# Block 1: query heads turned before the last input product, one index sum on GpSimd, memory products in twelve pieces

**Trace summary.** One profiled execution on the slowest core, in us unless ns is written; L12 is line 12 of the kernel. 1 busy time (PEld: TensorE's weight loads), 2 busy tenths in 40 slices (PEclk: granted clock), 3 DMA queues, 4 the chain that ended last, 5 costly groups with the idle time before them and its releaser, 6 DMA issues.

```text
span 1552.6 us, 21682 instructions
## 1 busy us (share of the span) xinstructions
PE 1497.1 (96%) x8433; PEld 1264.8 (81%) x8433; DVE 1062.8 (68%) x1713; ACT 778.0 (50%) x1162; POOL 123.2 (8%) x98
## 2 busy tenths in 40 slices
PE   8999999999899999999999999999999999999997
PEld 5877888888677888878877988888788779888886
DVE  7777587667766787676345566878863555677777
ACT  4563544444554444434565344666545653446563
POOL 0130000000210000011022000000010320000000
PEclk9999999999999999999999999999999999999999
DMA  7534655656235655644614745556536147345551
GB/s 260 196 101 138 217 190 190 212 172 209 93 119 172 235 190 190 226 157 135 193 56 152 252 134 172 185 190 216 176 121 195 54 151 257 126 168 184 189 190 66
DMA packets 184429, 265.03 MB, mean 171 GB/s; under 512 B 7368, under 2 KB 139398, under 8 KB 184200
## 3 DMA queue, kind: packets, MB, share of 16 engines
q1 hardware_dynamic: 178712, 258.38, 50.2%
q10 hardware_dynamic: 5616, 5.26, 1.0%
HBM read 258.38 MB, written 5.24 MB: 170 GB/s over the span
## 4 chain that ended last, share of the span: by engine, by line
PE 77%; DVE 13%; ACT 4%; issue 3%; DVEq 2%; POOL 1%; ACTq 0%; POOLq 0%; DMA 0%; SPq 0%
PE psw L815 18%; PE psw L814 8%; PE psw L742 8%; PE psw L744 7%; PE psw L743 7%; DVE wlo L1735 5%; PE psa L742 4%; PE psa L744 4%; PE psa L743 4%; PE psa L876 3%; PE psa L874 3%; PE psa L926 2%; PE psw L898 2%; PE psa L943 1%; PE psw L818 1%
## 5 line engine op out<-in xcount | busy, mean ns | idle before, releaser
L1735 DVE TENSOR_TENSOR wlo<-raw,whi 128x2048 fp32r<-128x2048 f32 (+3 forms) x199 | 449.9, 2266 | 124.5 <-ACT whi L1347 124.1
L815 PE MATMUL psw<-xboth,whi 128*128 128x512 f32 x1344 | 464.7, 396 | 1.2 <-DVE wlo L1735 1.2
L1347 ACT ACTIVATE whi<-raw 128x2048 fp32r<-128x2048 f32 (+3 forms) x199 | 375.0, 1885 | 175.6 <-PE psw L744 91.3
L814 PE MATMUL psw<-xboth,wlo 128*128 128x256 f32 x1176 | 327.9, 279 | 0.0
L815 PEld LDWEIGHTS psw<-xboth,whi 128*128 128x128 f32 x1344 | 242.7, 188 | 49.1 <-DVE wlo L1735 2.3
L814 PEld LDWEIGHTS psw<-xboth,wlo 128*128 128x128 f32 x1176 | 221.7, 189 | 7.5
L742 PE MATMUL psw<-whi,xboth 128*128 128x512 f32 (+3 forms) x472 | 181.8, 385 | 6.4 <-DVE wlo L1735 5.3
L744 PE MATMUL psw<-whi,xboth 128*128 128x512 f32 (+3 forms) x472 | 178.8, 379 | 0.0
L743 PE MATMUL psw<-wlo,xboth 128*128 128x512 f32 (+3 forms) x472 | 178.6, 378 | 0.0
L1409 ACT ACTIVATE r<-psw 128x512 f32<-128x512 f32 x88 | 52.5, 596 | 174.7 <-PE psw L815 164.2
L742 PE MATMUL psa<-whi,rr 128*128 128x512 f32 x352 | 137.5, 391 | 1.4 <-DVE rr L2365 1.3
(11 more groups left out here) (290 smaller groups left out, 2209.9 us busy)
## 6 DMA issues: line engine op xcount, KB each, us to landing
raw<-in_w_gu SPq DMA_DIRECT2D x44, 1024.0 KB, 5.1
raw<-in_ffn_w_up SPq DMA_DIRECT2D x42, 1024.0 KB, 5.1
raw<-in_w_down SPq DMA_DIRECT2D x22, 1024.0 KB, 4.9
raw<-in_ffn_w_down SPq DMA_DIRECT2D x22, 1024.0 KB, 4.8
raw<-in_w_in SPq DMA_DIRECT2D x20, 1024.0 KB, 5.3
raw<-in_xa_wkv SPq DMA_DIRECT2D x16, 1024.0 KB, 5.4
raw<-in_w_o SPq DMA_DIRECT2D x8, 1024.0 KB, 5.2
raw<-in_w_out SPq DMA_DIRECT2D x8, 1024.0 KB, 5.2
```

The costliest lines, as they stand in the source:

```text
L814: pe.matmul(bank[:, 0:S], wl[:, k, cols], xhi[:, k, :], start=False, stop=False)
L815: ins = pe.matmul(bank.rearrange("p (i s) -> p i s", i=2), wh[:, k, cols], xboth[:, :, k, :], start=k == 0, stop=k == KD - 1)
L1347: nc.scalar.activation(tile_flat("hi", i), tile_flat("raw", i), ACT.Copy).then_inc(hi_ready, 1)
L1735: v.tensor_tensor(tile_flat("lo", i), tile_flat("raw", i), tile_flat("hi", i).bitcast(F32), ALU.subtract).then_inc(lo_ready, 1)
```

**Timings so far.**

| what | value |
|---|---|
| runs | 1555.19, 1554.91, 1549.75 us, median 1554.91 us |
| span of the profiled execution | 1552.6 us |
| TensorE busy | 1497.1 us, 96% |
| VectorE busy | 1062.8 us, 68% |
| ScalarE busy | 778.0 us, 50% |
| GpSimd busy | 123.2 us, 8% |
| layer 0 of block 1: tile 1's index scores start, output product starts | 65.80 us, 118.41 us |
| layer 1 of block 1: the same | 396.33 us, 451.72 us |
| mean granted TensorE clock | 0.990 |

**Computes.**

```python
def hybrid_layer(x, p_i, positions, w_in, ...):
    h = x @ w_in
    qa, ka, va, qb, kb, vb, qi, ki, wi = jnp.split(h, cuts, axis=-1)
    qa, ka = rope(qa), rope(ka)            # 8 and 2 heads of 64
    qb, kb = rope(qb), rope(kb)            # 8 and 1 heads of 64
    qi = rope(qi)                          # 8 heads of 32
    ki = rope(layer_norm(ki, idx_k_g, idx_k_b))
    wi = wi * (IDX_HEADS ** -0.5 * IDX_DIM ** -0.5)
    oa = swa_sink_attention(qa, ka, va, sinks)
    ob = dsa_sparse_attention(qb, kb, vb, qi, ki, wi, k_top)
    mix = jnp.concatenate([oa, ob], axis=-1) @ w_o
    ...

    # in dsa_sparse_attention
    sc = jnp.einsum('bqhd,bsd->bqhs', qib, ki)
    idx_score = jnp.einsum('bqhs,bqh->bqs', jax.nn.relu(sc), wib)
    idx_score = jnp.where(causal, idx_score, NEG)
    _, sel = lax.top_k(idx_score, k_top)   # k_top = 64
    ...

def memory_cross_attn(x, memn, wq, wkv, wo):
    k, v = jnp.split(memn @ wkv, 2, axis=-1)
    ...
```

**Modification.**

- The ropes of the query heads of the sliding-window attention are taken apart from those of its key heads (VectorE for token tile 1, GpSimd for tile 0), and their transposes and the index scores of tile 1 stand between the two token tiles of the last input product (`query_heads`, before `(6, 1)`). Transposes go to other PSUM banks (`head_banks`).
- The rectified scores of tile 1 get a place of their own. GpSimd multiplies them by the head weights and sums them in a tree; VectorE keeps the sum of tile 0.
- VectorE does three rounds of the search in tile 0 before the rope of the last key heads and two behind it; the other eleven are spread over steps 0 to 5.
- The six memory halves become twelve pieces, half the contraction each: one before the attention, two at step 1, then one at each step from 2 to 10. The second half has bank 2, so that it needs no wait; the others bank 3. ScalarE copies a half out before the exponentials of its step, and sends it off behind them.

```diff
@@ -45,7 +45,11 @@
 MD = 96
 KVW = 160
 
-SLOTS1 = (1, 2, 3, 5, 7, 9)
+SLOTS1 = (1, 2, 4, 6, 8, 10)
+PIECES1 = (-1, 1, 1, 2, 3, 4, 5, 6, 7, 8, 9, 10)
+PIECE_BANKS = (3, 2, 3, 3, 3, 3)
+TOP_FIRST = (0, 3, 5)
+TOP_STEPS = {0: (0, 5, 6), 1: (0, 6, 8), 2: (1, 0, 2), 3: (1, 2, 4), 4: (1, 4, 6), 5: (1, 6, 8)}
 SLOTS2 = (0, 3, 5, 9, 11, 13)
 FIRST_HALF = {(1, 0): 0, (1, 1): 6, (2, 0): 14, (2, 1): 24}
 BORDER_HALF = 12
...
@@ -652,7 +657,8 @@
             for j in range(3):
                 add_param(1 + 2 * l + j // 2, 44 * (j % 2), w["ffn_conv_w_2"][l, j])
             add_param(2 + 2 * l, 44, w["ffn_conv_b_2"][l])
-        head_groups = [(10, 11), (12,), (5, 6), (7, 8), (9,), (0, 1), (2, 3), (4,)]
+        head_groups = [(10, 11), (12,), (0, 1), (2, 3), (4,), (5, 6), (7, 8), (9,)]
+        head_banks = [(psa, 0), (psa, 1), (psw, 0), (psw, 2), (psw, 3), (psa, 0), (psa, 1), (psa, 2)]
         n_const_dmas, n_param_dmas = len(const_dmas), len(param_dmas)
         block = ctx.enter_context(nc.Block())
 
...
@@ -876,6 +882,27 @@
                         ins = pe.matmul(out, memT[:, k, piece], weight[:, k, :], start=k == 0, stop=k == KD - 1)
                 ins.then_inc(tile_done if half else kv_part, 1)
 
+            def memory_pieces(l, step):
+
+                for p in range(2 * len(SLOTS1)):
+                    if PIECES1[p] != step:
+                        continue
+                    n, part_ = FIRST_HALF[1, l] + p // 2, p % 2
+                    key, half = (2, "kv", n // 16, n // 2 % 8), n % 2
+                    out = psa[:, PIECE_BANKS[p // 2], 0:TC]
+                    if part_ == 0:
+                        pe.wait_ge(*loaded(ti[key]))
+                        if p >= 4:
+                            pe.wait_ge(kv_staged, n)
+                    weight, piece = tile_view("raw", ti[key]), slice(half * P, (half + 1) * P)
+                    for k in range(4 * part_, 4 * part_ + 4):
+                        if key[3] < 4:
+                            ins = pe.matmul(out, weight[:, k, piece], memT[:, k, :], start=k == 0, stop=k == KD - 1)
+                        else:
+                            ins = pe.matmul(out, memT[:, k, piece], weight[:, k, :], start=k == 0, stop=k == KD - 1)
+                    if part_:
+                        ins.then_inc(tile_done if half else kv_part, 1)
+
             def memory_between(n, banks):
 
                 for half in range(2):
...
@@ -900,11 +927,13 @@
                         ins.then_inc(scores_done, 1)
                     if i > first:
                         filler(i - first)
-                    n = memory_slot(block, l, i - first)
-                    if n is not None:
-                        if n:
+                    if block == 1:
+                        memory_pieces(l, i - first)
+                    else:
+                        n = memory_slot(block, l, i - first)
+                        if n is not None:
                             pe.wait_ge(kv_staged, n)
-                        memory_half(n)
+                            memory_half(n)
                     if i == first:
                         filler(0)
                     if i - 3 >= first:
...
@@ -1069,6 +1099,15 @@
                     pe.wait_ge(heads_ready, 8 * l + 2)
                     index_scores(0)
 
+                def query_heads():
+                    for t in range(NT):
+                        pe.wait_ge(qa_roped[t], l + 1)
+                    pe.wait_ge(proj_ready, 8 * l + 6)
+                    head_turns(2)
+                    head_turns(3)
+                    pe.wait_ge(relu_done, NT * l + 1)
+                    index_scores(1)
+
                 def bank_free(g, t):
                     if g < 2:
                         pe.wait_ge(pp_ready, 4 * l + 2 * t + g + 1)
...
@@ -1078,32 +1117,37 @@
                 token_stage(1, "in", l, 7, x_in, 3, 0, bank_free,
                             {(2, 0): lambda: norm_turns(x_in, 1), (3, 0): param_turns,
                              (4, 0): memory_turns, (5, 0): first_heads,
-                             (6, 0): first_scores})
-                pe.wait_ge(relu_done, NT * l + 1)
-                index_scores(1)
-
+                             (6, 0): first_scores, (6, 1): query_heads})
+                pe.wait_ge(relu_done, NT * (l + 1))
+                memory_pieces(l, -1)
                 pe.wait_ge(proj_ready, 8 * (l + 1))
-                for q in range(2, 8):
-                    if q == 2:
-                        pe.wait_ge(qkb_roped, NT * (l + 1))
-                    if q == 5:
-                        for t in range(NT):
-                            pe.wait_ge(qka_roped[t], l + 1)
-                    if q >= 6:
-                        pe.wait_ge(heads_ready, 8 * l + q - 3)
+                for t in range(NT):
+                    pe.wait_ge(qka_roped[t], l + 1)
+                head_turns(4)
+                pe.wait_ge(qkb_roped, NT * (l + 1))
+                for q in range(5, 8):
                     head_turns(q)
-                pe.wait_ge(heads_ready, 8 * (l + 1))
-                pe.wait_ge(relu_done, NT * (l + 1))
+                pe.wait_ge(heads_ready, 8 * l + 5)
+
+                def heads_read(step):
+                    if step == 1:
+                        pe.wait_ge(heads_ready, 8 * (l + 1))
+                    if step == 3:
+                        pe.wait_ge(kv_staged, FIRST_HALF[1, l] + 2)
                 b0 = {SWA: 0, DSA: 5}
                 attention(
                     1, l,
                     lambda kind, h, t: headT[64 * (h // 4):64 * (h // 4) + 64, b0[kind] + h % 4, t * P:(t + 1) * P],
                     lambda kind, h, nk: headT[64 * (h // 4):64 * (h // 4) + 64, b0[kind] + 4, 0:nk],
                     lambda kind, h, kb: (proj1[:, kb, VA + DH * (h // 4):VA + DH * (h // 4) + DH] if kind == SWA
-                                         else proj1[:, kb, VB:VB + DH]))
-                pe.wait_ge(kv_staged, FIRST_HALF[1, l] + len(SLOTS1))
+                                         else proj1[:, kb, VB:VB + DH]),
+                    filler=heads_read)
+
+                def second_norm_turns():
+                    pe.wait_ge(kv_staged, FIRST_HALF[1, l] + len(SLOTS1))
+                    norm_turns((1, "1", l), 1)
                 token_stage(1, "o", l, 4, (1, "mix", l), 0, 3, before={(3, 1): lambda: norm_turns((1, "1", l), 0)})
-                token_stage(1, "pg", l, 4, (1, "1", l), 3, 0, before={(2, 0): lambda: norm_turns((1, "1", l), 1)})
+                token_stage(1, "pg", l, 4, (1, "1", l), 3, 0, before={(2, 0): second_norm_turns})
 
                 def next_p():
                     pe.wait_ge(ffn_summed, 2 * FS * (l + 1) - 1)
...
@@ -1436,6 +1485,10 @@
                             nc.scalar.activation(xhi[:, 2 * j - 2 * t:2 * j - 2 * t + 4, t * P:(t + 1) * P],
                                                  psa[:, 2, :].rearrange("p (k s) -> p k s", k=4),
                                                  ACT.Copy).then_inc(mix_hi, 1)
+                    half = memory_slot(block, l, i - first)
+                    if half is not None and block == 1:
+                        memory_store(half, stage[0][:, half % 2, :],
+                                     psa[:, PIECE_BANKS[half - FIRST_HALF[1, l]], 0:TC], False)
                     if i < first + count:
                         u, hf = divmod(i, 2)
                         kind, t = units[u][2:]
...
@@ -1453,9 +1506,11 @@
                                                            accum_out=den[:, u % 2, h:h + 1])
                         ins.then_inc(exp_done, 1)
                     filler(i - first)
-                    half = memory_slot(block, l, i - first)
                     if half is not None:
-                        memory_store(half, stage[block - 1][:, half % 2, :])
+                        if block == 1:
+                            memory_send(half, stage[0][:, half % 2, :])
+                        else:
+                            memory_store(half, stage[1][:, half % 2, :])
                     if first <= i - 2 < first + count:
                         n = i - 2
                         for m in range(chunk0[n], chunk0[n + 1]):
...
@@ -1506,16 +1561,14 @@
                     grp = head_groups[q]
                     nb = len(grp)
                     nc.scalar.activation(headT[:, grp[0]:grp[0] + nb, :],
-                                         bank2(psa if q < 2 else psw, q % 4)[:, 0:nb, :], ACT.Copy).then_inc(heads_ready, 1)
+                                         bank2(*head_banks[q])[:, 0:nb, :], ACT.Copy).then_inc(heads_ready, 1)
 
                 def rectified(t):
 
                     nk = (t + 1) * P
                     act.wait_ge(iscores_done, NT * l + t + 1)
-                    if t == 1:
-                        act.wait_ge(icomb_done, NT * l + 1)
                     for j in range(4):
```

(108 more changed lines are left out.)

**Forecast.** TensorE, 96% busy overall, waits for VectorE and ScalarE between block 1's last input product and the output product. Layer 0 -3.2, layer 1 -2.5, some 1 us a layer from shorter steps: nearly -8 us, 1547 us, range 1539 to 1555.

**Effect.** Change in run time: +0.44%.

The changed kernel takes 1560.13 us (median of 6 runs, 1559.05 to 1563.85); the kernel before, beside it, took 1554.49 us. The ratio is 1.0044, with a 95% interval of 1.0029 to 1.0059: slower by 0.4%. The profiled execution has a span of 1557.3 us against 1552.6.

What follows compares the result with a forecast made beforehand.

Steps and rivals of the forecast that it cites:

- the rope of the key heads, 1 us: Layer 1, before the first scores: VectorE's key-head rope, 1 us, comes behind the index sum and three top-k rounds.
- The strongest way to be slower: 2.3 us wait halves the clock before the last product; GpSimd's sum lengthens VectorE's first steps: 3 to 5 us a layer; slower 0.08.
- the wait for the rope of the eight query heads in layer 1: Last input product's second tile in layer 1 waits for another VectorE rope of eight heads, about 2.3 us.
- the shorter attention: First scores to output product: -5.2 us in layer 0, -6.8 in layer 1, from bank wait, slow clock and VectorE's steps.
- the wait for a copied memory bank: In the attention, the second memory half's wait for the first's bank goes: 1.4 us in layer 0, 3.03 in layer 1.
- the slow clock behind it: Most of the half-speed TensorE clock behind the memory-bank wait goes, about 2.8 us a layer.
- VectorE's shorter steps: Later attention steps get shorter as top-k rounds move ahead of the attention, some 1 us a layer gained.
- the five top-k rounds that left the stretch: Rounds of about 0.8 us, moved ahead of the attention, cancel most of the index sum there; later steps get shorter.
- late splits: Last memory piece ends one step later, holding back the output weights' splits, perhaps 1 us a layer lost.

**Why the prediction was wrong.**

The forecast was 1547 us, nearly 8 us faster; the kernel became 5.6 us slower by the medians. **The main cause:** the index sum moved to GpSimd runs at the same time as VectorE's rope of the last key heads, and holds it up. The rope's four operations lasted 6.07 us in layer 0 and 6.32 in layer 1, against 0.92 us in the kernel with the sum left out. TensorE waited 5.3 us for them and came out of the wait at half clock (granted clock 0.50). With the sum left out the kernel took 1545.45 us. Its two fronts (a front is the stretch from the first index scores of a layer to its first attention scores) were 6.4 and 6.7 us shorter than the changed kernel's, 13.2 of the 13.9 us between the two spans. With all the work done, but the sum begun only behind the rope, the kernel took 1552.35 us, level with the kernel before.

1. *The step that failed: "the rope of the key heads, 1 us".* That is its time alone. It was put on the path to the first scores, and GpSimd's sum was put at some 8 us next to VectorE, but the two were never laid over each other. The kernel's profile before had the sign: VectorE's two-input operations of the DSA rope in layer 1 took 0.75, 0.45, 0.46 and (two together) 0.90 us for tile 0, and the same operations took 1.87, 0.98, 0.99 and 1.83 for tile 1, where GpSimd was at its own rope:

```profile
385.28 0.75 DVE L1799 TENSOR_TENSOR sy<-r,cos 128x576 f32<-128x576 f32 x1
...
387.80 1.29 POOL L2420 TENSOR_TENSOR pt<-r,cos 128x512 f32<-128x512 f32 x1 [11.53 <-ACT r L1545]
...
387.83 1.87 DVE L1799 TENSOR_TENSOR sy<-r,cos 128x576 f32<-128x576 f32 x1
```

2. *How it holds up.* In the changed kernel (layer 0) the rope's first operation ended 0.16 us behind GpSimd's 3.60 us multiplication, whatever its own size; the next slipped between two operations of GpSimd; the one after lasted 2.36 us beside the next addition. The max and replace operations of the top-k search were not touched. The Trainium skill, page "SBUF — State Buffer", section "SBUF: two separate sides", says that VectorE and GpSimd share a port pair under an exclusive lock held for a whole instruction, which a VectorE operation with two inputs in SBUF needs against a GpSimd operation that reads SBUF. By that rule the rope is blocked and not merely slowed; the trace agrees.
3. *The strongest way to be slower named the overlap in the wrong place.* It was GpSimd's sum lengthening VectorE's first attention steps, with a loss of 3 to 5 us a layer. The cost was 6.4 and 6.7 us, at the rope ahead of the first step. When the sum was made to wait for the rope, the cost did move into the first steps, about 3 us a layer.
4. *Nearly right: the wait for the rope of the eight query heads in layer 1.* Forecast 2.3 us, measured 2.61. The half clock behind it was named only in the way to be slower. In the changed kernel it came: the eight transposes and sixteen index-score products behind the wait took 1.94 and 1.86 us, against 1.06 and 1.15 in layer 0. It need not come: in the kernel with the sum begun behind the rope, the same wait of 2.62 us was followed by a granted clock of 1.00. The wait and the half clock are what is left of the longer fronts: with the sum left out, layer 0's was as long as before the change, layer 1's 3.8 us longer.
5. *Near in size, in part by luck, and wrong in cause: the shorter attention.* From first scores to output product the forecast had -5.2 us in layer 0 and -6.8 in layer 1: 1.4 and 3.0 for the wait for a copied memory bank, 2.8 a layer for the slow clock behind it, and 1 for VectorE's shorter steps. Measured were -4.0 and -7.1. The forecast gave most of it to pieces and a second bank. With whole halves in one bank put back alone, the stretch was only 1.75 and 1.95 us longer, as much as the one piece that moves ahead of it, and the wait for the copied bank was 0.3 us and none. With the index sum put back on VectorE alone, the stretch was 45.80 and 46.21 us, 3.1 and 3.7 longer than in the changed kernel. So the larger part is VectorE, which no longer has a sum of 4.3 us between the first scores and its first softmax operation; what the five top-k rounds that left the stretch are worth was not tried alone. And the 2.8 us of layer 0 were never there: before the change the half behind that wait took 3.72 us there, at a granted clock of 1.00.
6. *A term that was nothing: 1 us a layer for late splits.* From the output product's start to the first wide FFN product it was 47.5 us before and after, in both layers.
7. *What the other parts are worth.* The sum put back on VectorE, behind the rope, made the kernel 1554.34 us, ratio 1.0002 (0.9985 to 1.0019): the other parts together are level with the kernel before. What gain there is to have is VectorE's relief. With the sum on GpSimd it was lost at the rope, and with the sum begun later most of it went in the first attention steps (1552.35 us, against 1545.45 with no sum at all). Left open is a sum cut into short operations on GpSimd; that was not tried.

**What to carry to other kernels.**

Before moving elementwise work from VectorE to GpSimd, lay its long operations over VectorE's timeline: each two-input VectorE operation inside them can cost up to the rest of the GpSimd operation, and a chain of small ones on the critical path can pay more than once (four operations of 0.92 us together took 6.07). A wait of TensorE can cost more than its length: behind the 5.3 us here the work started at half clock in both layers, behind 2.6 us in one kernel and not in another. When a stretch gets shorter, undo each part before crediting it; here the memory pieces gave 1.75 of 4.0 us in one layer and 1.95 of 7.1 in the other.

**What the runs showed of the hardware.**

- A VectorE operation's size did not set its time beside GpSimd: operations on 4, 64 and 128 columns lasted 2.24, 2.36 and 2.19 us, about up to the end of the GpSimd operation that ran.
- A scaling of 4 columns by one constant (tensor_scalar, one tensor input) was held up as well: 2.34 us where it takes 0.16 otherwise. The Trainium skill, page "SBUF — State Buffer", section "Who interferes with whom", says that tensor_scalar can enter a mode that uses both ports, and can then contend, when its operands meet certain conditions; this row agrees.
- GpSimd's sum was not seen to slow: its multiplication of 2048 columns took 3.60 us and its three additions 4.61 to 4.63, both beside the rope and begun behind it. It is not always so: in the kernel before, GpSimd's own rope product of 256 columns lasted 0.79 us in layer 0 and 1.25 in layer 1, where VectorE's DSA rope ran all the while.
